# Prompt attention with keys in token order: blocks of values from token 0, masked corners as zeros in PSUM, scores cut at a bank

## The edit

Keys are taken in token order, meta tokens first. The value blocks are keys 0-127, 128-255, 256-383, 384-511, and a tail of the last 16 keys, 512-527. With blocks shifted by 16, each block of 128 keys reaches into queries half a block earlier: query block j sees 16 keys of block j+1, and only its later 64 queries do. Those 64 queries by 16 keys are transposed by a "tail" of 64 rows (partitions 64 to 127) and 16 columns; the other 112 rows of the area stay zeros, which VectorE writes once for each layer into three places of PSUM (semaphore "padded"). The value products have 512, 448, 320, 192 and 64 columns in place of 512, 384, 256, 128 and 512. The scores of query block 3 start at column 400 of their PSUM buffer and are computed as 112 and 416 columns in place of 512 and 16. The values are built over the same token blocks, the ScalarE copies take the new shapes and order.

```diff
-        P_OUT_AT = (0, 512, 1024, 896)
+        def Pt_of(c):
+            return Pp_[:, 1872:2064] if c == 3 else Pt[:, (0, 512, 960)[c]:(512, 960, 1280)[c]]
...
-                        for c in range(0, n, 512):
-                            w = min(n, c + 512)
-                            e = mm(ps[:, c:w], Y[0:100, h, META + P * j:META + P * j + P], KT[0:100, h, c:w])
+                        cut = 112 if j == 3 else n
+                        for c, w in ((0, cut), (cut, n)):
+                            if c < w:
+                                e = mm(ps[:, c:w], Y[0:100, h, META + P * j:META + P * j + P], KT[0:100, h, c:w])
...
+                def tail(to, j):
+                    return pe.transpose(to[0:META, :], Pp(h, j)[CH:P, P * (j + 1):P * (j + 1) + META], ident[CH:P, CH:P])
+
                 for j in range(4):
                     pe.wait_ge(S("probs"), l * NU + 4 * h + j + 1)
-                    e = tr(WB[:, P * j:P * j + P], Pp(h, j)[:, META:META + P])
+                    e = tr(WB[:, P * j:P * j + P], Pp(h, j)[:, 0:P])
                 e.then_inc(S("turned"), 1)
+                tail(WB[:, 512:512 + CH], 0)
                 for j in range(1, 4):
-                    tr(WB[:, 512 + P * (j - 1):512 + P * j], Pp(h, j)[:, META + P:META + 2 * P])
-                tr(WB[:, 896:1024], Pp(h, 3)[:, META + 3 * P:META + 4 * P]).then_inc(S("turned"), 1)
+                    e = tr(WB[:, 448 + P * j:448 + P * j + P], Pp(h, j)[:, P:2 * P])
+                e.then_inc(S("turned"), 1)
+                tail(G[1][:, 0:CH], 1)
                 for j in range(2, 4):
-                    e = tr(G[1][:, P * (j - 2):P * (j - 1)], Pp(h, j)[:, META + 2 * P:META + 3 * P])
+                    tr(G[1][:, P * j - 192:P * j - CH], Pp(h, j)[:, 2 * P:3 * P])
+                tail(G[1][:, 320:320 + CH], 2)
+                tr(G[1][:, 384:512], Pp(h, 3)[:, 3 * P:4 * P]).then_inc(S("turned"), 1)
+                tail(G[1][:, 512:512 + CH], 3)
...
-                e = tr(G[1][0:DT, 3 * P:4 * P], kvn[:, PT + DT * h:PT + DT * h + DT])
-                e.then_inc(S("turned"), 1)
-                for j in range(4):
-                    e = tr(G[1][0:META, 512 + P * j:512 + P * j + P], Pp(h, j)[:, 0:META])
-                e.then_inc(S("turned"), 1)
+                tr(G[1][0:DT, 5 * P:6 * P], kvn[:, PT + DT * h:PT + DT * h + DT]).then_inc(S("turned"), 1)
...
                 for c in range(4):
-                    mm(o[:, P * c:SEQ], vt[:, c, VH * h:VH * h + VH], Pt[:, P_OUT_AT[c]:P_OUT_AT[c] + SEQ - P * c], c == 0, False)
-                mm(o, v_meta[:, VH * h:VH * h + VH], pt_meta, False, True).then_inc(S("oa"), 1)
+                    q = max(0, P * c - CH)
+                    mm(o[:, q:SEQ], vt[:, c, VH * h:VH * h + VH], Pt_of(c), c == 0, False)
+                mm(o[:, SEQ - CH:SEQ], v_tail[:, VH * h:VH * h + VH], pt_tail, False, True).then_inc(S("oa"), 1)
...
+                pe.wait_ge(S("padded"), l + 1)
                 prompt_turn(l, 0)
...
+                step(fill(WB[:, 512:512 + CH], 0.0))
+                dve.wait_ge(S("keys3"), l + 1)
+                step(fill(G[1][:, 0:CH], 0.0))
+                did(fill(G[1][:, 320:320 + CH], 0.0), "padded")
```

More of the change, by code:

```diff
@@ L146, in build @@
         mx = sb(pr, "mx", [P, 8, 4])
-        v_meta = R[0:META, 128:128 + HM * VH]
-        pt_meta = acc[0:META, 0:SEQ]
+        v_tail = R[0:META, 128:128 + HM * VH]
+        pt_tail = acc[0:META, 0:CH]
         p_mm = acc[0:META, SEQ:SEQ + P]
-        pt_mm = Pp_[0:META, 1872:2000]
+        pt_mm = acc[0:META, P:2 * P]
         mxm = R[0:META, 0:3 * HM].rearrange("p (a h) -> p a h", a=3)
@@ L280, in P_scores @@
         def P_scores(j):
-            c, n = (0, 144, 528, 0)[j], unit_keys(j)
+            c, n = (0, 144, 0, 400)[j], unit_keys(j)
             return (G[0] if j < 2 else WA)[:, c:c + n]
-        P_OUT_AT = (0, 512, 1024, 896)
+        def Pt_of(c):
+            return Pp_[:, 1872:2064] if c == 3 else Pt[:, (0, 512, 960)[c]:(512, 960, 1280)[c]]
         def unit_keys(j):
@@ L708, in meta_out @@
                 for h in range(HM):
-                    e = mm(G[0][0:VH, 640 + META * h:640 + META * h + META], v_meta[:, VH * h:VH * h + VH],
+                    e = mm(G[0][0:VH, 640 + META * h:640 + META * h + META], vt[0:META, 0, VH * h:VH * h + VH],
                            pt_mm[:, META * h:META * h + META])
@@ L719, in prompt_turn @@
                     pe.wait_ge(S("ntok"), l * DB + h)
+                def tail(to, j):
+                    return pe.transpose(to[0:META, :], Pp(h, j)[CH:P, P * (j + 1):P * (j + 1) + META], ident[CH:P, CH:P])
                 for j in range(4):
                     pe.wait_ge(S("probs"), l * NU + 4 * h + j + 1)
-                    e = tr(WB[:, P * j:P * j + P], Pp(h, j)[:, META:META + P])
+                    e = tr(WB[:, P * j:P * j + P], Pp(h, j)[:, 0:P])
                 e.then_inc(S("turned"), 1)
+                tail(WB[:, 512:512 + CH], 0)
                 for j in range(1, 4):
-                    tr(WB[:, 512 + P * (j - 1):512 + P * j], Pp(h, j)[:, META + P:META + 2 * P])
-                tr(WB[:, 896:1024], Pp(h, 3)[:, META + 3 * P:META + 4 * P]).then_inc(S("turned"), 1)
+                    e = tr(WB[:, 448 + P * j:448 + P * j + P], Pp(h, j)[:, P:2 * P])
+                e.then_inc(S("turned"), 1)
+                tail(G[1][:, 0:CH], 1)
                 for j in range(2, 4):
-                    e = tr(G[1][:, P * (j - 2):P * (j - 1)], Pp(h, j)[:, META + 2 * P:META + 3 * P])
+                    tr(G[1][:, P * j - 192:P * j - CH], Pp(h, j)[:, 2 * P:3 * P])
+                tail(G[1][:, 320:320 + CH], 2)
+                tr(G[1][:, 384:512], Pp(h, 3)[:, 3 * P:4 * P]).then_inc(S("turned"), 1)
+                tail(G[1][:, 512:512 + CH], 3)
                 if 1 <= h < 5:
                     for b in (2 * h - 2, 2 * h - 1):
-                        cs, new = slice(PT + DT * b, PT + DT * b + DT), G[1][:, 256 + DT * (b % 2):256 + DT * (b % 2) + DT]
+                        cs, new = slice(PT + DT * b, PT + DT * b + DT), G[1][:, 576 + DT * (b % 2):576 + DT * (b % 2) + DT]
                         mm(new, ql[:, P * b:P * b + P], kvn[:, cs], True, False)
                         mm(new, qpe(b), kpe[64:96, cs], False, True)
-                e = tr(G[1][0:DT, 3 * P:4 * P], kvn[:, PT + DT * h:PT + DT * h + DT])
-                e.then_inc(S("turned"), 1)
-                for j in range(4):
-                    e = tr(G[1][0:META, 512 + P * j:512 + P * j + P], Pp(h, j)[:, 0:META])
-                e.then_inc(S("turned"), 1)
+                tr(G[1][0:DT, 5 * P:6 * P], kvn[:, PT + DT * h:PT + DT * h + DT]).then_inc(S("turned"), 1)
             def prompt_out(l, h):
@@ L876, in values @@
                 def values(i):
-                    cs = slice(META + P * i, META + P * i + P) if i < 4 else slice(0, META)
+                    cs = slice(P * i, min(P * i + P, PT))
                     if i == 0:
@@ L1241, in take_turned @@
                 def take_turned(h):
-                    for i, (ps, dst) in enumerate(((WB[:, 0:512], Pt[:, 0:512]), (WB[:, 512:1024], Pt[:, 512:1024]),
-                                                   (G[1][:, 0:256], Pt[:, 1024:1280]),
-                                                   (G[1][0:META, 512:1024], pt_meta))):
+                    for i in range(4):
                         act.wait_ge(S("turned"), l * NU + 4 * h + i + 1)
@@ L1248, in take_turned @@
                             act.wait_ge(S("oa"), l * HM + h)
[L1249 to L1253, removed]
+                        if i < 2:
+                            e = f(Pt_of(i), WB[:, 512 * i:512 + 448 * i], ACT.Copy)
+                        elif i == 2:
+                            step(f(Pt_of(2), G[1][:, 0:320], ACT.Copy))
+                            e = f(Pt_of(3), G[1][:, 320:512], ACT.Copy)
+                        else:
+                            if 1 <= h < 5:
+                                did(f(s_new[:, 2 * DT * (h - 1):2 * DT * h], G[1][:, 576:576 + 2 * DT], ACT.Copy), "new_taken")
+                            did(f(ntok[:, P * h:P * h + P], G[1][0:DT, 5 * P:6 * P], ACT.Copy), "ntok")
+                            e = f(pt_tail, G[1][0:META, 512:512 + CH], ACT.Copy)
+                        did(e, "Pt")
                 def sample_exp(b):
@@ L1882, in take_values @@
                     c = 512 * (i % 2)
-                    did(cp(vt[:, i, :] if i < 4 else v_meta, WB[0:P if i < 4 else META, c:c + 512]), "vt")
+                    did(cp(vt[:, i, :] if i < 4 else v_tail, WB[0:P if i < 4 else META, c:c + 512]), "vt")
                 def take_head(h):
```

## The computation

```python
CHUNK = 64; N_META = 16; Q_BLOCK = 128; MLA_HEADS = 8; V_HEAD = 64
s = (q_lat . kv_lat + q_pe . k_pe) * scale
allowed = (q_pos // CHUNK)[:, None] >= (k_pos // CHUNK)[None, :]   # meta positions are -16..-1
p = softmax(where(allowed, s, -inf))
o = p @ values                                                     # float32
```

## Baseline

| | before |
|---|---|
| median of 3 runs | 1954.42 us (1952.07 to 1955.24) |
| profiled execution: time, span | 1952.93 us, 1951.1 us |
| TensorE busy, share of the span | 1883.9 us, 97% |
| VectorE / ScalarE / GpSimd busy | 57% / 39% / 5% |
| chain of work that ended last | TensorE 80%, VectorE 10%, ScalarE 6% |
| TensorE busy in 310 to 330 and 330 to 350 us | 20.00 of 20 us each, granted clock 1.00 |

### Its profile

How to read it: one execution, slowest core, us unless ns; L and a number is a source line. 1 busy time by engine, 2 the same in 40 slices (tenths; PEclk the granted TensorE clock), 3 DMA queues, 4 the chain that set the end, 5 groups by cost and what they waited for, 6 DMA issues and landing times.

```text
span 1951.1 us, 30230 instructions
## 1 busy us (share of the span) xinstructions
PE 1883.9 (97%) x12028; PEld 1733.1 (89%) x12028; DVE 1109.0 (57%) x1785; ACT 755.4 (39%) x1217; POOL 95.8 (5%) x105
## 2 busy tenths in 40 slices
PE   7999999999999999999999999999999999999996
PEld 6999876589999999999989998656989999999994
DVE  5677775435766316663567778554267651365535
ACT  5444546435422222223453444464363222222234
POOL 0000023200000000000000000250000000000000
PEclk9999999999999999999999999999999999999998
DMA  4312121322122221222121112314112222122211
GB/s 172 94 56 67 62 71 39 121 69 66 60 75 78 75 76 65 81 71 76 65 98 46 56 66 69 79 47 133 52 40 87 77 76 76 66 76 77 76 55 60
DMA packets 46380, 143.83 MB, mean 74 GB/s; under 512 B 5952, under 2 KB 11968, under 8 KB 46216
## 3 DMA queue, kind: packets, MB, share of 16 engines
q1 hardware_dynamic: 38704, 124.12, 19.5%
q10 hardware_dynamic: 7536, 17.78, 2.6%
HBM read 130.80 MB, written 8.65 MB: 71 GB/s over the span
## 4 chain that ended last, share of the span: by engine, by line
PE 80%; DVE 10%; ACT 6%; issue 2%; DMA 1%; ACTq 0%; SPq 0%; DVEq 0%
PE G L464 65%; PE WA L464 9%; PE WB L464 3%; DVE wlo L1539 1%; DVE DE L1539 1%; PE G L468 1%; ACT sq L1009 1%; DVE tmp L1539 1%; DMA wraw<-in_wstream 1%; DVE Z L1539 1%; PE WB L468 1%; ACT whi L1009 1%; DVE Y L1539 1%; ACT R L1009 1%; ACT Hh L1009 1%
## 5 line engine op out<-in xcount | busy, mean ns | idle before, releaser
L464 PE MATMUL G<-Hh,wlo 128*128 128x328 f32 x2144 | 689.7, 322 | 16.8 <-DVE Hl L1539 12.0
L464 PE MATMUL G<-Hh,whi 128*128 128x328 f32 x2144 | 674.5, 315 | 0.0
L464 PE MATMUL G<-Hl,whi 128*128 128x328 f32 x2144 | 668.8, 312 | 0.0
L464 PEld LDWEIGHTS G<-Hh,wlo 128*128 128x128 f32 x2144 | 406.2, 189 | 27.0 <-DVE Hl L1539 16.1
L464 PEld LDWEIGHTS G<-Hh,whi 128*128 128x128 f32 x2144 | 405.5, 189 | 2.4 <-issue 0.4
L1009 ACT ACTIVATE whi<-wraw 128x1024 fp32r<-128x1024 f32 (+2 forms) x200 | 205.2, 1026 | 518.4 <-PE G L464 488.8
L464 PEld LDWEIGHTS G<-Hl,whi 128*128 128x128 f32 x2144 | 405.6, 189 | 0.0
L1539 DVE TENSOR_TENSOR wlo<-wraw,whi 128x1024 fp32r<-128x1024 f32 (+2 forms) x200 | 236.6, 1183 | 243.5 <-ACT whi L1009 230.4
L464 PE MATMUL G<-gl,whi 128*128 128x328 f32 x704 | 220.4, 313 | 0.0
L464 PE MATMUL G<-gh,wlo 128*128 128x328 f32 x704 | 220.2, 313 | 0.0
L464 PE MATMUL G<-gh,whi 128*128 128x328 f32 x704 | 219.6, 312 | 0.0
(11 more groups left out here) (246 smaller groups left out, 2392.0 us busy)
## 6 DMA issues: line engine op xcount, KB each, us to landing
wraw<-in_wstream SPq DMA_DIRECT2D x192, 512.0 KB, 3.3
ckT<-in_ckT SPq DMA_DIRECT2D x12, 512.0 KB, 3.8
ctok<-in_ctok SPq DMA_DIRECT2D x12, 512.0 KB, 3.4
S<-in_s ACTq DMA_DIRECT2D x8, 512.0 KB, 5.2
o_sst<-S ACTq DMA_DIRECT2D x8, 512.0 KB, 2.9
o_y<-Y SPq DMA_DIRECT2D x16, 164.0 KB, 1.9
ckT<-in_ckT ACTq DMA_DIRECT2D x4, 512.0 KB, 3.8
ctok<-in_ctok ACTq DMA_DIRECT2D x4, 512.0 KB, 3.7
```

Of the source, the lines that this page charges most:

```text
L464: return pe.matmul(out, lhsT, rhs, start=start, stop=stop, skip_group_check=True)
```

## On the chip

The kernel now needs 1.2% more time.

| | before | after |
|---|---|---|
| median of 8 runs each | 1953.57 us (1947.81 to 1961.82) | 1977.29 us (1974.89 to 1984.46) |
| ratio to before | 1 | 1.0123, 95% interval 1.0102 to 1.0143 |
| profiled execution: time, span | 1952.93, 1951.1 us | 1978.53, 1976.7 us |

The kernel is 1.2% slower, by 23.7 us, where 1953 us had been forecast. These are the first parts of the page of after: busy time by engine, and TensorE in 40 slices with its granted clock.

A forecast was written before the change was run, and what follows sets the result against it. TensorE was taken to bound the sixteen heads: 0.8 us a head saved (12.6 us in all), nearly all eaten by 0.6 to 0.8 us for row-count changes; sum about -0.1 us a head, -1.5 us in all, so 1953 us (1944 to 1959).

The forecast's parts named there:

- TensorE bounds these heads: Sixteen heads of prompt attention: TensorE busy for all 20 us of each middle stretch, so time saved or added counts in full.
- The savings in value product and scores: Per head: value product streams 256 columns fewer, 0.43 us saved; scores lose two 16-column passes and shrink, 0.16 us saved.
- The price of the tails at full clock: Transposes of each head: tails save up to 0.2 us by width, but row-count changes add 0.8, perhaps 0.6 us.
- narrower transposes: Each head's four meta transposes of 0.11 us become 64 columns wide, saving up to 0.2 us.
- eight changes of row count: Four 64-row tails between 128-row transposes: about 0.1 us a change, 0.8 us a head, perhaps 0.6.
- full clock was taken as given: Prompt attention heads: TensorE claimed to run at full granted clock in each 20 us middle stretch.
- The forecast's way to slower: Tails: each row-count change costs 0.15 us and tails save nothing; 1964 us at worst, 1959 more likely; chance of slower 0.22.
- The wait for the zeros: The "padded" wait adds at most 0.3 us per layer, as zeros are written while TensorE does the meta scores.

## Looking back

### Why the prediction was wrong

The kernel was forecast at 1953 us (1944 to 1959) and came out at 1977.29 us, 1.0123 times the time before (1.0102 to 1.0143).

**The main cause.** Each head now has four transposes of 64 rows ("tails") spread among ten transposes of 128 rows, so TensorE changes its row count eight times in a stretch where it did not before. That costs 3.5 us directly (16 heads of 0.22 us), and by keeping TensorE's granted clock at half in parts of prompt attention it costs some 20 us, the rest of the 23.7 us. With the tails made from 128 rows and all else of the change kept, the kernel took 1945.14 us, 32 us less than with tails of 64 rows and 8.2 us less than before the change. In reverse, four such 64-row transposes per head added to the kernel before took it from 1953.3 to 1994.23 us, while four of 128 rows took it to 1960.52 us.

**That TensorE bounds these heads: right.** At full clock a head's gain and loss on TensorE passed straight to its period, 8.74 us before, 8.96 us after, 8.15 us with tails of 128 rows. Sixteen times the 0.59 us between the first and the last is 9.4 us; 8.2 us were measured.

**The savings in value product and scores: right.** Forecast were 0.43 and 0.16 us a head; the value product went from 3.30 to 2.87 us and the scores from 2.55 to 2.39 us.

**The price of the tails at full clock: right in kind, too small.** The forecast took up to 0.2 us a head off for narrower transposes and put 0.6 to 0.8 us on for eight changes of row count, 0.4 to 0.8 us together. The part with the transposes grew by 0.81 us, from 2.89 to 3.70 us. A tail so takes 0.20 us more, (3.70 - 2.89) / 4, than the 128-row transpose of 0.11 us that it replaces, although it streams half the columns. With the four tails side by side they started 0.06 us apart. If that is the price of a tail without changes, its two changes cost 0.25 us, and the eight of a head 1.0 us (an estimate). So a head did not get 0.1 us shorter but 0.22 us longer, 3.5 us in all. With that alone the time would have been about 1957 us, within the range. The Trainium skill, "TensorEngine Tiling (Array Packing)", section "Key Properties", says that a change of tiling mode, and not of the tile alone, drains TensorE. The runs agree in kind, if 64 rows are such a mode: the changed kernel with its four 64-row transposes put side by side had them start 0.06 us apart, and took 1948.68 us.

**The step that failed: full clock was taken as given.** The forecast said that TensorE runs these heads at full granted clock, and priced every term at that clock; the rows that it went by cover 310 to 350 us, not the start of the stretch. The other 20 us of the loss are half clock. In layer 0 the clock falls behind the wait for the values, in both kernels. In the kernel before, it is back after 3.4 us. With the tails spread it stayed at 0.50 for 20.5 us (294.2 to 314.7 us) and fell twice more for 3.4 us each, at 335.2 and 345.4 us, right behind the transposes of a head that also carries sample products; layer 1 repeats this, with 20.5, 3.4 and 3.4 us. The stretch from the meta scores to the last head grew by 12.0 us in layer 0 and 10.6 us in layer 1, of which the direct price explains under 2 us each. The added half clock, 20.5 + 3.4 + 3.4 - 3.4 = 23.9 us a layer, could cost up to 12 us a layer if TensorE bounded all of it. With tails of 128 rows, with 64-row tails side by side, and with extra transposes of 128 rows in the kernel before, half clock at this place of layer 0 lasted 3.4 us, and in layer 1 no bit was longer than that; it lasted 23.9 and then again 10.2 us in layer 0, 20.5 and 10.2 us in layer 1, when extra transposes of 64 rows were put into the kernel before.

The trace of before could have warned of it: the clock was at 0.50 from 292.2 to 295.6 us there, during the transposes that the change makes thinner, and again from 1258.2 to 1261.6 us, near the end of such transposes in layer 1. The forecast's way to slower priced a change of row count at 0.15 us, more than the estimate above (1.0 us for eight, 0.13 us each), and still named only 1959 to 1964 us, for want of the clock. The Trainium skill, "TensorE: Matmul & The Clock Gate", section "A second HAM failure mode: psum-queue depth-cycling", tells of a kernel in which frequent tiny idle times between groups of matmuls made the clock swing. The runs here resemble that only in part: weight loads stand idle for 0.17 us ahead of a 64-row transpose at full clock and 0.33 us at half clock, but the profile counts TensorE's matmuls as busy for 20.50 of 20.50 us at a granted clock of 0.50, and the clock stayed low rather than swung. That these idle bits are what keeps it low is not shown.

**The wait for the zeros: right.** The forecast allowed 0.3 us a layer for TensorE waiting until VectorE has written the zeros. By their weight loads in layer 0, the first transposes start 0.53 us after the meta scores, against 0.51 us before (293.94 to 294.47 us, 291.59 to 292.10 us).

What is open: the runs show that spread changes of row count keep the clock low, and that the same 64-row work side by side does not. What the chip counts to set the clock they do not show.

### What to carry to other kernels

Price a matmul or transpose by the row counts of its neighbours, not by its columns alone: a 64-row transpose among 128-row ones took 0.31 us where a 128-row one of twice the columns took 0.11 us, so keep partial-row work in one block, or give it all 128 rows and let the next write cover what is too much. And where a change makes TensorE's work thinner near a place at which the clock already falls, add a case in which the half clock stays: here a loss of 0.22 us a head (3.5 us in all) came with some 20 us by the clock.

### What the runs showed that was not expected

- Full rows and double columns were faster: the same kernel took 1945.14 us with transposes of 128 rows and 128 columns, and 1977.29 us with 64 rows and 64 columns.
- Half clock lasted although TensorE was shown busy throughout: granted 0.50 for 20.5 us, over scores and transposes with no wait for another engine.
- Putting the four 64-row transposes side by side, with no other work removed, gave back 28.6 us (1977.29 to 1948.68 us).
